# Splitting pick, deal and gates into parts of their own, and reordering the queries, in a decoder layer with expert retrieval

### Which function is being tuned?

```python
h = x @ w_in[l]                                   # all projections of the mixer
attn = sliding_window_attention(...)              # 8 heads, window 128, sinks
ret = retention_chunkwise(...)                    # 4 heads, chunks of 128
merged = sigmoid(gate_a) * (attn @ w_attn_branch[l]) + sigmoid(gate_b) * (ret @ w_ret_branch[l])
x = layer_norm(DEEPNORM_ALPHA * x + merged @ w_out[l], ...)      # x1
q = (x @ w_query).reshape(T, 8, 2, 128)                          # 8 heads, two halves each
half_vals, half_idx = top_k(q . sub_keys, 16)                    # per half, 128 keys
top_scores, top_pos = top_k(half_vals[0] + half_vals[1], 16)     # of 256 sums
experts = take(half_idx[0] * 128 + half_idx[1], top_pos)
gates = softmax(top_scores)
act = gelu(peer_down[experts] . x); y = sum(gates * act * peer_up[experts])
x = layer_norm(DEEPNORM_ALPHA * x + y, ...)
```

### Which lines change?

The list of parts is put in another order: each query from the third on is projected one head sooner, into one of two buffers; the pick, the dealing of the experts to the other partition layout, the softmax subtraction, the exponential and the gates are separate parts. The parts of the tail get new places. In block 0 the lead takes in queries 2 and 3. TensorE's first parts of the next block may enter from group 31 on in block 0, before from group 36. The norm of a block's first tile writes x1 directly, without the later copy, and half of its statistics are taken between the output projections.

```diff
-    + [p for h in range(PH) for p in [("query", h), ("halves", h)] + ([("pick", 0, h // 2)] if h % 2 else [])]
-    + [("softmax", 0), ("gates", 0), ("publish",)]
+    + [p for h in range(PH) for p in ([("query", h)] if h < 2 else []) + ([("query", 2)] if h == 2 else [])
+       + ([("query", h + 1)] if 2 <= h < PH - 1 else []) + [("halves", h)] + ([("softmax", 0)] if h == PH - 1 else [])
+       + ([("pick", 0, h // 2)] if h % 2 else [])]
+    + [("exp", 0), ("deal", 0), ("gates", 0)]
 )
-TAIL = tuple([p for h in range(PH) for p in [("rank", h)] + ([("pick", 1, h // 2)] if h % 2 else [])] + [("softmax", 1), ("gates", 1)])
-FIRST = PARTS[:PARTS.index(("query", 0))] + [("begin",)] + [
-    p for h in range(PH) for p in [("query", h), ("halves", h)]
-    + ([("gates0", h // 2 - 1)] if h % 2 == 0 and h > 2 else [])
-    + ([("pick", 0, h // 2), ("softmax0", h // 2)] + ([("gates0", 0)] if h == 1 else []) if h % 2 else [])
-] + [("gates0", 3)]
+TAIL = tuple([p for h in range(PH) for p in [("rank", h)] + ([("softmax", 1)] if h == PH - 1 else [])
+              + ([("pick", 1, h // 2)] if h % 2 else [])] + [("exp", 1), ("deal", 1), ("gates", 1)])
+FIRST = PARTS[:PARTS.index(("query", 0))] + [("begin",)]
+for _p in PARTS[PARTS.index(("query", 0)):PARTS.index(("softmax", 0))]:
+    FIRST += [("softmax0", _p[2]), _p] if _p[0] == "pick" else [_p]
+    if _p[0] == "query" and _p[1] in (2, 3):
+        FIRST += [("exp0" if _p[1] == 2 else "gates0", 0)]
+    elif _p[0] == "query" and _p[1] in (5, 7):
+        FIRST += [("exp0", (_p[1] - 3) // 2)]
+    elif _p[0] == "halves" and _p[1] in (4, 6):
+        FIRST += [("gates0", _p[1] // 2 - 1)]
+FIRST += [("softmax0", 3), ("pick", 0, 3), ("exp0", 3), ("gates0", 3)]
...
-TAIL_AT = [HEAD + 3 * n for n in range(len(TAIL))]
-FIRST_TAIL_AT = [FOLLOW_END + 1 + 2 * n for n in range(len(TAIL))]
+TAIL_AT = [HEAD + 3 * n for n in range(len(TAIL) - 5)] + [HEAD + n for n in (31, 33, 34, 36, 39)]
+FIRST_TAIL_AT = [FOLLOW_END + 1 + 2 * n for n in range(len(TAIL) - 5)] + [FOLLOW_END + n for n in (22, 23, 24, 25, 27)]
...
-    ("probs", 1, 1): 4, ("turn", 1, 1): 7, ("x1turn", 0): 5}
+    ("probs", 1, 1): 4, ("turn", 1, 1): 7, ("x1turn", 0): 5, ("exp", 0): 4, ("exp0", 3): 4, ("deal", 0): 3, ("gates", 0): 3}
...
-        queryT = attnT[:, 0:2, :]
+        queryT = attnT[:, :, :].rearrange("p (w a) n -> p w a n", w=2)
...
-                        copy(queryT[:, :, :].rearrange("p a n -> p (a n)"), (*part, 0), b)
+                        copy(queryT[:, pos[0] % 2].rearrange("p a n -> p (a n)"), (*part, 0), b)
...
-                        spread(g, mix, done, ahead=g >= FIRST_MIX_START or not own, begin=FIRST_MIX_START if own else MIX_START)
+                        spread(g, mix, done, ahead=g > FOLLOW_END or not own, begin=FIRST_MIX_START if own else MIX_START)
...
+                        if n % 2:
+                            for bank_emptied, turn in stands(b, ("out", n - 1, 0), ("out", n, 0)):
+                                dve.wait_ge(bank_emptied, turn)
+                            for i in range(TILES):
+                                ins = dve.bn_stats(stats[:, 2 * i + n // 2, :], x1n[:, i, n // 2 * 512:n // 2 * 512 + 512])
+                            ins.then_inc(step, 1)
+                            dve.wait_ge(step, count())
                     elif kind == "norm":
                         t = pos[0]
                         if t == 0:
-                            for i in range(TILES):
-                                for n in range(2):
-                                    ins = dve.bn_stats(stats[:, 2 * i + n, :], x1n[:, i, n * 512:n * 512 + 512])
...
-                        dve.scalar_tensor_tensor(out=x1n[:, t, :], in0=x1n[:, t, :], scalar=rstd[:, t:t + 1],
+                        if t == 0 and started(b):
+                            dve.wait_ge(stored, at(b - 1, 16 * TILES, 16))
+                        dve.scalar_tensor_tensor(out=(x1n if t else x1)[:, t, :], in0=x1n[:, t, :], scalar=rstd[:, t:t + 1],
                                                  in1=par[:, R_MB:R_FG], op0=ALU.mult, op1=ALU.add).then_inc(x1_ready, 1)
...
-                        if q == 3 or parts is FIRST:
-                            ins.then_inc(step, 1)
-                            dve.wait_ge(step, count())
-                            deal(expert[:, t, :], ranked[:, :], slice(q, q + 1) if parts is FIRST else slice(0, 4)).then_inc(experts_published, 1)
+                        ins.then_inc(step, 1)
+                        dve.wait_ge(step, count())
+                        if parts is FIRST:
+                            deal(expert[:, t, :], ranked[:, :], slice(q, q + 1)).then_inc(experts_published, 1)
+                    elif kind == "deal":
+                        deal(expert[:, pos[0], :], ranked[:, :]).then_inc(experts_published, 1)
```

More of the change, by code:

```diff
@@ L90 @@
     ("branch", "ret_out", "norm"), 3) | dict.fromkeys(("scores", "halves", "pick"), 2) | {
-    ("probs", 1, 1): 4, ("turn", 1, 1): 7, ("x1turn", 0): 5}
+    ("probs", 1, 1): 4, ("turn", 1, 1): 7, ("x1turn", 0): 5, ("exp", 0): 4, ("exp0", 3): 4, ("deal", 0): 3, ("gates", 0): 3}
 EFFORT = np.cumsum([_EFFORT.get(p, _EFFORT.get(p[0], 1)) for p in PARTS]).tolist()
-FOLLOW_EFFORT = np.cumsum([_EFFORT.get(p[0], 1) for p in FOLLOW]).tolist()
+FOLLOW_EFFORT = np.cumsum([_EFFORT.get(p, _EFFORT.get(p[0], 1)) for p in FOLLOW]).tolist()
 PAIRS = [p for p in PARTS if p[0] in ("kv", "qa", "qr", "kr", "vr", "gr", "gate", "out", "query")
@@ L103 @@
 for _p in PARTS:
-    _n = {"scores": 2, "turn": 2, "ret_scores": 2, "ret_out": 2, "x1turn": 2, "norm": 0, "rank": 0, "pick": 0, "softmax": 0, "gates": 0, "probs": 0, "publish": 0}
+    _n = {"scores": 2, "turn": 2, "ret_scores": 2, "ret_out": 2, "x1turn": 2, "norm": 0, "rank": 0, "pick": 0, "softmax": 0, "gates": 0, "probs": 0, "exp": 0, "deal": 0}
     USES += [(*_p, i) for i in range(_n.get(_p[0], 1))]
@@ L392, in mixer @@
                         if i == 0 and started(b):
-                            act.wait_ge(published, at(b, TILES, 0))
+                            act.wait_ge(published, at(b, 1, 0))
                         copy(qT[:, 2 * i:2 * i + 2, :].rearrange("p j n -> p (j n)"), (*part, 0), b, HD ** -0.5)
@@ L459, in mixer @@
                     elif kind == "query":
-                        copy(queryT[:, :, :].rearrange("p a n -> p (a n)"), (*part, 0), b)
-                    elif kind == "softmax0":
+                        copy(queryT[:, pos[0] % 2].rearrange("p a n -> p (a n)"), (*part, 0), b)
+                    elif kind == "exp0":
                         q = pos[0]
@@ L464, in mixer @@
                         act.activation(topv[:, 2 * q:2 * q + 2, :], topv[:, 2 * q:2 * q + 2, :], ACT.Exp).then_inc(first_exp, 1)
-                    elif kind == "softmax":
+                    elif kind == "exp":
                         t = pos[0]
@@ L680, in mixer @@
                                 last = pe.transpose(bank[:, k * P:k * P + P],
-                                                    x1n[:, t, (4 * i + k) * P:(4 * i + k + 1) * P], ident)
+                                                    (x1n if t else x1)[:, t, (4 * i + k) * P:(4 * i + k + 1) * P], ident)
                             last.then_inc(bank_full, 1)
@@ L691, in mixer @@
                                 last = pe.matmul(bank[:, (t * 2 + half) * P:(t * 2 + half + 1) * P],
-                                                 queryT[:, half, t * P:t * P + P], keys[:, half, :],
+                                                 queryT[:, h % 2, half, t * P:t * P + P], keys[:, half, :],
                                                  start=True, stop=True)
@@ L915, in mixer @@
                         if t == 0:
-                            for bank_emptied, turn in stands(b, *(("out", n, 0) for n in range(4))):
-                                dve.wait_ge(bank_emptied, turn)
-                            for i in range(TILES):
-                                for n in range(2):
-                                    ins = dve.bn_stats(stats[:, 2 * i + n, :], x1n[:, i, n * 512:n * 512 + 512])
-                            ins.then_inc(step, 1)
-                            dve.wait_ge(step, count())
                             settle(dve)
@@ L975, in mixer @@
                                                        in1=part_e[:, 1, :], op0=ALU.mult, op1=ALU.add)
-                        if q == 3 or parts is FIRST:
-                            ins.then_inc(step, 1)
-                            dve.wait_ge(step, count())
-                            deal(expert[:, t, :], ranked[:, :], slice(q, q + 1) if parts is FIRST else slice(0, 4)).then_inc(experts_published, 1)
+                        ins.then_inc(step, 1)
[4 more added lines that the diff above has]
+                        deal(expert[:, pos[0], :], ranked[:, :]).then_inc(experts_published, 1)
                     elif kind == "begin":
                         dve.wait_ge(x1_ready, TILES)
```

(20 more changed lines are left out.)

### Where does the old version spend its time?

One profiled execution on the slowest core, in us unless ns is written; L12 is line 12 of the kernel. 1 busy time (PEld: TensorE's weight loads), 2 busy tenths in 40 slices (PEclk: granted clock), 3 DMA queues, 4 the chain that ended last, 5 costly groups with the idle time before them and its releaser, 6 DMA issues.

```text
span 3253.0 us, 35761 instructions
## 1 busy us (share of the span) xinstructions
PE 2307.3 (71%) x10624; PEld 1252.9 (39%) x10624; DVE 2187.4 (67%) x5296; ACT 814.1 (25%) x2961; POOL 1143.0 (35%) x1028
## 2 busy tenths in 40 slices
PE   8894566879877568788767568788877554456554
PEld 7793233546545225354434134454534110001000
DVE  1317688885478878766478878866477988765444
ACT  1101232332222223322122223422222222222222
POOL 0002342333342433433333434433333444445442
PEclk9997787989888789899988788888988777777777
DMA  4244998999999999999999999999999999999997
GB/s 181 88 159 189 373 421 344 391 385 413 407 421 382 407 418 421 393 418 421 421 421 405 402 413 407 405 414 421 421 421 419 375 421 421 419 407 420 421 422 322
DMA packets 170553, 1238.80 MB, mean 381 GB/s; under 512 B 18928, under 2 KB 19056, under 8 KB 20208
## 3 DMA queue, kind: packets, MB, share of 16 engines
q0 software_dynamic: 147456, 1073.81, 80.1%
q1 hardware_dynamic: 21744, 158.44, 12.2%
q10 hardware_dynamic: 1152, 4.19, 0.3%
HBM read 1232.17 MB, written 4.19 MB: 380 GB/s over the span
## 4 chain that ended last, share of the span: by engine, by line
DMA 32%; PE 29%; DVE 21%; issue 11%; ACT 4%; POOL 2%; DVEq 0%; POOLq 0%; ACTq 0%; SPq 0%
DMA rows<-rows_dram,expert 31%; PE ps L706 10%; PE ps L565 10%; DVE rows L1117 6%; PE ps L560 3%; PE ps L670 2%; POOL rows L371 2%; PE ps L657 1%; DVE rest L758 1%; DVE laid L1062 1%; ACT diag L487 1%; DVE expert L1054 1%; DVE onehot L964 1%; DVE onehot L969 1%; DVE part_e L971 1%
## 5 line engine op out<-in xcount | busy, mean ns | idle before, releaser
L371 POOL DMA_INDIRECT rows<-rows_dram,expert x1024 | 1142.8, 1116 | 2077.3 <-PE ps L706 1503.5
L1117 DVE CUSTOM_DVE_ANT_0 rows<-rows,laid 128x1024 f32<-128x1024 f32 x1024 | 1223.9, 1224 | 666.7 <-DMA rows<-rows_dram,expert 635.4
L706 PE MATMUL ps<-rows,diag 128*32 128x512 f32 x4096 | 1095.3, 746 | 745.0 <-ACT diag L487 744.5
L706 PEld LDWEIGHTS ps<-rows,diag 128*32 128x32 f32 x4096 | 207.2, 126 | 1489.9 <-ACT diag L487 1040.2
L565 PE MATMUL ps<-xT,weights 128*128 128x256 f32 x2880 | 668.0, 392 | 45.7 <-DVE ret L877 29.2
L565 PEld LDWEIGHTS ps<-xT,weights 128*128 128x128 f32 x2880 | 558.3, 196 | 204.3 <-issue 92.5
L477 ACT ACTIVATE hact<-hdot 128x2 f32<-128x2 f32 x512 | 103.9, 203 | 1887.5 <-DVE hdot L1117 1887.0
L487 ACT ACTIVATE diag<-const,hact 128x32 f32<-128x32 f32 x1024 | 272.7, 313 | 97.0 <-PE ps L706 80.9
L480 ACT ACTIVATE hact<-hact,gate 128x1 f32<-128x1 f32 x1024 | 245.6, 287 | 16.8
L560 PEld LDWEIGHTS ps<-weights,xT 128*128 128x128 f32 x1152 | 133.9, 196 | 13.1 <-issue 12.9
L560 PE MATMUL ps<-weights,xT 128*128 128x128 f32 x1152 | 136.6, 280 | 0.0
(11 more groups left out here) (145 smaller groups left out, 1426.2 us busy)
## 6 DMA issues: line engine op xcount, KB each, us to landing
weights<-weights_dram SPq DMA_DIRECT2D x140, 1024.0 KB, 9.1
rows<-rows_dram,expert POOLq DMA_INDIRECT x1024, 15.6
xT<-xT_dram SPq DMA_DIRECT2D x4, 1024.0 KB, 7.8
x1n<-xn_dram SPq DMA_DIRECT2D x4, 1024.0 KB, 13.5
out_dram<-x ACTq DMA_DIRECT2D x8, 512.0 KB, 8.6
par<-par_dram SPq DMA_DIRECT2D x1, 2308.0 KB, 14.9
const<-const_dram SPq DMA_DIRECT2D x1, 730.0 KB, 8.1
keys<-keys_dram SPq DMA_DIRECT2D x1, 128.0 KB, 14.7
```

The costliest lines, as they stand in the source:

```text
L371: pool.indirect_dma_start(out=rows[:, buf].rearrange("p a d -> p (a d)"), out_offset=None, in_=rows_d, in_offset=bass.IndirectOffsetOnAxis ...
L706: last = pe.matmul(acc[quadrant((s0 + i) % NQ), t, n * 512:n * 512 + 512], diag[:, g % 2, i, :], rows[:, buffer(g, i), 1, n * 512:n * 512 ...
L1117: ins = dve.tensor_tensor_reduce(rows[:, buf, 0, :], rows[:, buf, 0, :], laid[:, first + i, :], 1.0, 0.0, ALU.mult, ALU.add, hdot[:, g % D ...
```

### How long did it take before?

| | before |
|---|---|
| time, median of 3 runs | 3254.27 us (3253.91 to 3256.82) |
| time of the profiled execution | 3256.52 us, span 3253.0 us |
| TensorE busy / weight loads | 2307.3 us (71%) / 1252.9 us (39%) |
| VectorE busy | 2187.4 us (67%) |
| ScalarE busy | 814.1 us (25%) |
| GpSimd busy | 1143.0 us (35%) |
| mean granted TensorE clock | 0.846 |
| gather queue | 1073.81 MB, 80.1% of 16 DMA engines' span |
| queue of the weights | 158.44 MB, 12.2% |
| 0 to 200 us, DMA share | 0.42, then 0.35 |
| 520 to 900 us | DMA share 0.96, 389 GB/s |
| 2100 to 2500 us | DMA share 1.01, 419 GB/s |
| start of the first gather | 293.94 us |

### Did it help?

Faster: a run takes 0.58% less time than it did.

| | before | after |
|---|---|---|
| time, median | 3254.69 us (5 runs, 3253.91 to 3256.82) | 3235.05 us (5 runs, 3230.82 to 3241.18) |
| ratio | | 0.9942, 95% interval 0.9931 to 0.9953 |
| span of the profiled execution | 3253.0 us | 3232.6 us |
| DMA share and rate, 294 to 545 us | 0.93, 378 GB/s | 1.00, 411 GB/s |
| DMA share and rate, 545 to 1090 us | 0.98, 401 GB/s | 0.97, 398 GB/s |

The kernel is 19.6 us faster. Work and bytes are the same. The difference lies in one stretch: from 294 to 545 us, (411 - 378) GB/s times 251 us is 8.3 MB, and 8.3 MB at 421 GB/s is 19.7 us. Two smaller ones nearly cancel: before 294 us the kernel after moves 2.1 MB more (136 against 129 GB/s), from 545 to 1090 us 1.6 MB less.

What follows compares the result with a forecast made beforehand. Gather DMA was taken to bound the kernel from the first gather on. Terms of -1.5, -4, -5 and -3 us sum to -13.5 us, less some that comes back: -12 us, 3242 us, range 3228 to 3256.

Steps and rivals of the forecast that it cites:

- forecast bound: From the first gather on, gather DMA bounds the kernel, with a share of 1.01 at 420 GB/s where undisturbed.
- before the first gather: Lead of block 0: shorter chain from statistics and second query, less the subtractions' cost; sum -1.5 us.
- the hole at 520 us: 520 to 540 us, share 0.60: next block's first three projections enter one by one from group 31; -5 of 8 us.
- the turns of the blocks: 1040 to 1060 us and later turns: query ahead, tile copy gone, pick cut in three; -1 us each, -3 us.
- The statistics: Before the first gather: two of four bn_stats move ahead of the last two output projections, 1.2 us less.
- the second query's projection: Before the first gather: it and its copy no longer wait for first scores and one buffer, about 1 us gained.
- the subtraction: Before the first gather: two small softmax subtractions now stand before the pick and give back about 0.5 us.
- The hole at 360 to 400 us: Block 0, share 0.82: queries 2 and 3 in the lead let the next quarter be dealt two groups earlier; -4 us.

### Why the prediction held in its total and missed in steps

The prediction was 12 us faster, 3242 us, with a range of 3228 to 3256; measured were 19.6 us (3235.05 against 3254.69, ratio 0.9942). The forecast bound, gathers at 420 GB/s with gains possible only before the first gather and in stretches where the DMA share falls, held: bytes and the work did not change, and a DMA share of 1.00 instead of 0.93 from 294 to 545 us is worth 19.7 us. That the total came out near is partly luck: of the four terms added up, one (the hole at 520 us) had both its cause and nearly its size right, one hole closed for another reason than the one given, and what the turns of the blocks gained was given back.

The main cause of the outcome is two pauses in block 0, in which TensorE freed no gather buffers. In the first, near 365 us, ScalarE's queue held an exponential of 0.23 us in front of a ready gelu while the exponential's input stood behind VectorE's pick and deal: ScalarE stood for 14.89 us, the gelu ran 9.4 us late, and the DMA share from 360 to 400 us was 0.82. (Two later stands of 7.79 us lay in windows with a full share, 1.01.) In the second, 21 us of projections of the next block lay in one lump between two weighted sums, and the share from 520 to 540 us was 0.60. Moving the exponential alone (with the subtraction that feeds it), in the kernel before, gave a ratio of 0.9982; spreading the lump alone, 0.9979; both together 0.9959 (0.9947 to 0.997), which is 13 of the 19.6 us.

Point by point:

- Before the first gather, -1.5 us forecast (its terms, -1.2, -1 and +0.5, add up to -1.7). The first gather came 1.68 us earlier in the trace, but the terms were not those forecast, and the agreement is luck. The statistics gave 0.79 us net of a new wait; the second query's projection, forecast to free about 1 us, gave nothing, since in the new list it still follows the first query's scores; the subtraction cost 0.40 us. The rest, 1.29 us, was there at 214 us, ahead of everything that the change touches; the first gather of one and the same lead swings by nearly 2 us between executions and chips (292.26 to 294.16 us). What the change itself gave here is 0.4 us.
- The hole at 360 to 400 us, -4 us forecast, because the next quarter of experts would be dealt earlier by projecting two queries in the lead. This is the step that failed. The quarter was dealt two groups earlier, as forecast (group 7 instead of 9, ending at 357.95 instead of 372.65 us), and the hole closed, but that quarter had not been awaited: in the kernel before, GpSimd had gathers ahead of it to issue until 383 us. The exponential's place closed the hole: with that edit alone, and no queries in the lead, 360 to 400 us ran at 1.01 and the kernel gained 6 us (0.9982). Put back behind the pick in the changed kernel, for two of its three quarters, it cost 9 to 11 us (0.9975 against 0.9947 and 0.9942), but that edit moved a query projection too. The list of what ScalarE waited for, by line, would have shown 30.5 us on that one exponential.
- The queries in the lead matter all the same, in another way: taken out with their effort left in the table, they pushed every later part back, the second quarter's experts came 13.10 us and its gates 15.73 us late, and the gain was gone (1.0002). With their effort set to nothing, so that the later parts kept their groups, it was back (0.9951, the changed kernel beside it 0.9947). So the time at which that quarter is dealt is a deadline that must be met, and it was met before; dealing it earlier still is no gain.
- The hole at 520 to 540 us, -5 us forecast. The mechanism was right, the term a little small: with the lump alone spread, in the kernel before, it measured 7 us (0.9979); with the lump put back into the changed kernel, 7 to 8 us (0.9967 against 0.9947 and 0.9942). The hole held 8 us of transfer by the DMA share, (1.01 - 0.60) of 20 us, so nearly all of it reached the end.
- The turns of the blocks, -1 us at each of three, -3 us. At the turns themselves more was won than that: the lead over the kernel before, as a mean over 64 gathers, rose from 18.7 to 21.3, from 18.5 to 20.9 and from 17.8 to 19.2 us. But blocks 1 and 2 gave 2.8 and 3.1 us back before they ended, so that nothing is left of it in the total: 18.7 us ahead at the end of block 0, 19.4 in the last 64 gathers. All six traced kernels with the new list of parts show such steps (0.9 to 2.6 us a turn), the three with the old list do not (-1.3 to 0.7). Which of the edits makes them, and what takes them back, was not tested.
- What the two edits leave, 4 to 6 us (0.9959 against 0.9947 and 0.9942), is open: the intervals overlap. If it is real, it arises in block 0: the changed kernel is ahead of the kernel with only the two edits by 2.5 us over the first ten gathers and by about 5 us over gathers 65 to 128, in one trace each. One thing that would make it is only argued: the lead now loads five instead of three weight tiles of 1 MB between 244 and 294 us (102 to 103 against 64 GB/s there), which is about 2 MB taken from the stretch bound by DMA, or some 4.6 us at 421 GB/s, an estimate. No run changed that alone.

### What carries over to other kernels?

When a ring of buffers feeds a core that DMA bounds, look at the DMA share in windows of 20 us and ask, at each dip, what stood at the head of each in-order queue: an instruction of 0.23 us that waits for another engine can cost more than any busy row shows. Not every such stand costs: of three found here, two lay where the DMA share was full, so the share at that time comes first and the wait second. A part that spans engines should be cut where its engines wait for each other, so that the late half can stand behind ready work. And an estimate in a table of efforts is a deadline in disguise: an entry moved or added shifts all that follows, and the first late result may cost the whole gain.

### What did the runs show of the hardware that was not expected?

- Two table loads of ScalarE round one exponential cost 2.6 us of its queue (load at 366.27, exponential at 367.57, load at 367.81, gelu at 369.11). No run took them out; ScalarE waits 170.0 us for dot products from 300 to 560 us, which leaves room to hide them.
- Gathers of 8 KB rows ran at 418 to 425 GB/s in nine of ten windows of 20 us with a full DMA share, with TensorE busy 4 or 20 of 20 us and VectorE 8 or 18 of 20: no contention between engines and gathers was seen. The Trainium skill, "HBM Reference", section "Specifications (TRN2)", gives about 425 GB/s for a core that streams alone, which the trace bears out.
